# Another order of TensorE's work in the attention stage of a decoder kernel, with moved loads and stores of x

### What is the reference?

```python
def mla_attend(q_lat, q_pe, q_pos, ckv, kpe, k_pos):
    s = (jnp.einsum("bqhc,bkc->bhqk", q_lat, ckv, preferred_element_type=jnp.float32)
         + jnp.einsum("bqhr,bkr->bhqk", q_pe, kpe, preferred_element_type=jnp.float32)) * MLA_SCALE
    s = jnp.where(k_pos[None, None, None, :] <= q_pos[None, None, :, None], s, -jnp.inf)
    p = jax.nn.softmax(s, axis=-1).astype(ckv.dtype)
    return jnp.einsum("bhqk,bkc->bqhc", p, ckv)
...
# each layer: x <- LN1(ALPHA*x + W_out(sum_i sigmoid(g_i) * branch_i)); x <- LN2(ALPHA*x + ConvGatedFFN(x))
```

### What was edited?

In the loop over units TensorE now does the first half of the latent scores (groups 0 and 1), then the prompt scores (even units) or the prompt transposes (odd units), then the transposes of the unit before, then the second half of the latent scores, the rotary scores and the values. ScalarE and VectorE take the prompt copies first to match. The weighted prompt values go to bank 4 in place of bank 0, so the prompt scores, and no longer the latent scores, wait for `yb_lo`. After the loop ScalarE makes the first mix weights and three rows of X's high part before the last copy to `PT`. SyncE starts all four loads of X after the values of unit 28, ahead of the first two mix weights. The store of X between the layers is one transfer at the end in place of four along the way.

```diff
--- before.py
+++ after.py
@@ -422,18 +422,17 @@
                     fetch(l, U_IN + m, W_IN + m, D)
                 for m in range(2):
                     fetch(l, U_UQ + m, W_UQ + m, QT * 384)
-                sp.wait_ge(S["pv_mm"], CREDIT["pv_mm"] + l * NU2 + 30)
-                past(sp)
-                fetch(l, U_MIX, W_MIX, D)
-                sp.wait_ge(S["g_landed3"], 16 * NQ * landings(l, NU2 - 1))
+                sp.wait_ge(S["pv_mm"], CREDIT["pv_mm"] + l * NU2 + 29)
                 past(sp)
                 for c in range(4):
                     k = slice(2 * c, 2 * c + 2)
                     sp.dma_start(X[:, k, :], (x_save if l else x_t)[:, k, :]).then_inc(S[f"x_in{c}"], 16)
-                    if c == 1:
-                        sp.wait_ge(S["a_s_mm"], (l + 1) * 16)
-                        past(sp)
-                        fetch(l, U_MIX + 1, W_MIX + 1, D)
+                sp.wait_ge(S["pv_mm"], CREDIT["pv_mm"] + l * NU2 + 30)
+                past(sp)
+                fetch(l, U_MIX, W_MIX, D)
+                sp.wait_ge(S["a_s_mm"], (l + 1) * 16)
+                past(sp)
+                fetch(l, U_MIX + 1, W_MIX + 1, D)
                 units(l, U_MIX + 2, W_MIX + 2, 30, D)
                 sp.wait_ge(S["ol_mm"], (l + 1) * 2)
                 past(sp)
@@ -501,11 +500,6 @@
                     for half in range(2):
                         for k in range(DT):
                             add_bias(half, k)
-                            if n % 2 == 1 and k % 4 == 3:
-                                pool.wait_ge(S["n_x"], ln(n, half, k + 1))
-                                ks = slice(k - 3, k + 1)
-                                pool.dma_start(x_save[:, ks, half_of(half)], X[:, ks, half_of(half)])\
-                                    .then_inc(S["x_saved"], 16)
 
             for l in range(DEPTH):
                 for u in range(NU2):
@@ -514,7 +508,7 @@
                         pool.wait_ge(S["mask"], 1)
                         pool.wait_ge(S["n_lo"], ln(0, 1))
                     if u == 0 and l > 0:
-                        pool.wait_ge(S["x_saved"], 64 * l)
+                        pool.wait_ge(S["x_saved"], 16 * l)
                     if u == 1:
                         pool.wait_ge(S["mm_done0"], CREDIT["mm_done0"] + l * NM + M_UQ + 2)
                         pool.wait_ge(S["w_lo"], l * NU + U_UQ + 2)
@@ -535,6 +529,10 @@
                 past(pool)
                 norm(l, 2 * l, M_OUT)
                 norm(l, 2 * l + 1, M_DOWN[1])
+                if l < DEPTH - 1:
+                    pool.wait_ge(S["n_x"], ln(2 * l + 1, 1))
+                    pool.dma_start(x_save, X[:, :, :]).then_inc(S["x_saved"], 16)
+
 
         @block.scalar
         def _(act):
@@ -830,7 +828,7 @@
                 def weighted(v):
                     i, qt, q = prompt_unit(v)
                     act.wait_ge(S["a_pv"], l * 16 + v + 1)
-                    copy(YBH[:, i, q], PS[:, 0, 256:256 + P]).then_inc(S["yb_hi"], 1)
+                    copy(YBH[:, i, q], PS[:, 4, 0:P]).then_inc(S["yb_hi"], 1)
 
                 for u in range(NU2):
                     v = u // 2
@@ -840,8 +838,8 @@
                         prompt_exponentials(v)
                         exponentials(u)
                     else:
+                        second_head(v)
                         probs(u - 1)
-                        second_head(v)
                         exponentials(u)
                         weighted(v)
 
@@ -849,11 +847,11 @@
                     act.wait_ge(S[f"x_in{k // 2}"], 16 * (l + 2))
                     copy(XH[:, k, :], X[:, k, :]).then_inc(S["xr_hi"], 1)
 
-                probs(NU2 - 1)
                 weight_hi(l * NU + U_MIX)
                 act.wait_ge(S["pv_mm"], CREDIT["pv_mm"] + l * NU2 + NU2 - 1)
                 for k in range(3):
                     rows_hi(k)
+                probs(NU2 - 1)
                 act.wait_ge(S["a_turned"], (l + 1) * 32)
                 weight_hi(l * NU + U_MIX + 1)
                 act.wait_ge(S["pv_mm"], CREDIT["pv_mm"] + l * NU2 + NU2)
@@ -1263,12 +1261,11 @@
                     i, qt, q = prompt_unit(v)
                     n = max(2, qt + 1) * P
                     if v == 0:
-                        pe.wait_ge(S["kn_lo"], (l + 1) * 4)
                         pe.wait_ge(S["v_even"], (l + 1) * 2)
                         pe.wait_ge(S["v_odd"], (l + 1) * 2)
                     else:
-                        for e in range(2):
-                            pe.wait_ge(S[f"a_pt{e}"], l * 16 + v)
+                        pe.wait_ge(S["yb_lo"], l * 17 + v)
+                        pe.wait_ge(S["a_pt1"], l * 16 + v)
                     out = [PS[:, 4 + e, :] for e in range(2)]
                     half = [slice(64 * e, 64 * e + 64) for e in range(2)]
                     for e in range(2):
@@ -1296,7 +1293,7 @@
                         pe.wait_ge(S[f"a_pt{e}"], l * 16 + v + 1)
                     for k in range(qt + 1):
                         for e in range(2):
-                            mm = pe.matmul(PS[64 * e:64 * e + 64, 0, 256:256 + P],
+                            mm = pe.matmul(PS[64 * e:64 * e + 64, 4, 0:P],
                                            VT8[:, k, (2 * i + e) * VH:(2 * i + e + 1) * VH],
                                            PTB8[:, e, k * P:(k + 1) * P], start=(k == 0), stop=(k == qt))
                     mm.then_inc(S["a_pv"], 1)
@@ -1304,19 +1301,21 @@
                 pe.wait_ge(S["qs_turned"], (l + 1) * 32)
                 for u in range(NU2):
                     v = u // 2
-                    if u % 2 == 0:
-                        prompt_scores(v)
-                        if u >= 1:
-                            turn_probs(u - 1)
-                            pe.wait_ge(S["yb_lo"], l * 17 + v)
                     pe.wait_ge(S[f"g_landed{u % 4}"], 16 * NQ * landings(l, u))
                     if u == 0:
                         pe.wait_ge(S["kn_lo"], (l + 1) * 4)
-                    latent_scores(u, (0, 1, 2, 3))
+                    if u == 1:
+                        pe.wait_ge(S["v_even"], (l + 1) * 2)
+                        pe.wait_ge(S["v_odd"], (l + 1) * 2)
+                    latent_scores(u, (0, 1))
+                    if u % 2 == 0:
+                        prompt_scores(v)
+                    else:
+                        turn_prompt_probs(v)
+                    if u >= 1:
+                        turn_probs(u - 1)
+                    latent_scores(u, (2, 3))
                     rotary_scores(u)
-                    if u % 2 == 1:
-                        turn_probs(u - 1)
-                        turn_prompt_probs(v)
                     if u >= 1:
                         values(u - 1)
                     if u % 2 == 1:
@@ -1326,7 +1325,7 @@
 
                 def swap_sums():
                     pe.wait_ge(S["cmb"], l + 1)
-                    pe.wait_ge(S["a_pt0"], (l + 1) * 16)
+                    pe.wait_ge(S["yb_lo"], l * 17 + 16)
                     pe.matmul(PS[:, 4, 0:2 * DB], C["swap"], CMB[:, :, :].rearrange("p a b -> p (a b)"), start=True, stop=True)\
                         .then_inc(S["sw_mm"], 1)
 
@@ -1365,7 +1364,6 @@
                         tile_of(l, u + 3, 1, m + m1, par, kts, yh, yl,
                                 w=lambda part, k: (WH, WL)[part][1][:, (k0 + k) * P:(k0 + k + 1) * P])
 
-                pe.wait_ge(S["yb_lo"], l * 17 + 16)
                 mix_tile(0, first=True)
                 with pe.Fori(1, DT) as i:
                     mix_tile(i)
@@ -1782,7 +1780,7 @@
                 def weighted_lo(v):
                     i, qt, q = prompt_unit(v)
                     dve.wait_ge(S["yb_hi"], l * 17 + v + 1)
-                    lo(YBL[:, i, q], PS[:, 0, 256:256 + P], YBH[:, i, q]).then_inc(S["yb_lo"], 1)
+                    lo(YBL[:, i, q], PS[:, 4, 0:P], YBH[:, i, q]).then_inc(S["yb_lo"], 1)
 
                 for u in range(NU2):
                     v = u // 2
@@ -1793,8 +1791,8 @@
                         if u >= 1:
                             accumulate(u - 1)
                     else:
+                        first_head(v)
                         maximum(u)
-                        first_head(v)
                         accumulate(u - 1)
                         weighted_lo(v)
```

### What does the profiler show before the change?

The page is one execution under the profiler, slowest core; times in us unless marked ns, Lnnn a source line. Parts: engine busy times, 40 slices in busy tenths (PEclk is TensorE's granted clock), DMA queues, the critical chain, the costliest instruction groups (busy, mean ns, idle before and its releaser), DMA issues.

```text
span 2161.2 us, 43191 instructions
## 1 busy us (share of the span) xinstructions
PE 2072.7 (96%) x17502; PEld 1914.3 (89%) x17502; DVE 1185.7 (55%) x2004; ACT 799.5 (37%) x1502; POOL 404.2 (19%) x407
## 2 busy tenths in 40 slices
PE   7989999999998999999989899999999999999997
PEld 7876667999998999999989766679999889999997
DVE  4754445333478752666658444453335876436665
ACT  4333335222354431333443333352223543223334
POOL 0024552000042000000350255510001610000012
PEclk9989999999999999999999899999999999999999
DMA  7347997222432232225452399962224332312252
GB/s 257 107 146 273 353 350 273 76 87 78 148 123 88 88 104 66 78 87 174 137 193 67 136 321 355 347 241 76 80 85 155 107 98 78 107 62 85 80 191 71
DMA packets 88849, 325.69 MB, mean 151 GB/s; under 512 B 10576, under 2 KB 15568, under 8 KB 88592
## 3 DMA queue, kind: packets, MB, share of 16 engines
q1 hardware_dynamic: 46512, 169.51, 24.1%
q0 software_dynamic: 37440, 144.98, 18.4%
q10 hardware_dynamic: 4768, 9.37, 1.3%
HBM read 315.52 MB, written 7.26 MB: 149 GB/s over the span
## 4 chain that ended last, share of the span: by engine, by line
PE 86%; DVE 8%; ACT 3%; DMA 2%; issue 1%; DVEq 1%; POOL 0%; SPq 0%; ACTq 0%; POOLq 0%
PE PS L981 63%; PE PS L1229 5%; PE PS L1258 5%; DVE m_WL L1401 2%; DMA m_WS<-in_w_units 2%; PE PS L1249 1%; PE PS L1240 1%; ACT m_WH L542 1%; PE PS L1012 1%; PE PS L1283 1%; DVE m_X L1435 1%; DVE m_XS L1446 1%; PE PS L1281 1%; PE PS L1299 1%; PE PS L1290 1%
## 5 line engine op out<-in xcount | busy, mean ns | idle before, releaser
L981 PE MATMUL PS<-m_XS,m_WH 128*128 128x288 f32 x5120 | 920.1, 297 | 31.3 <-DVE m_WL L1401 18.8
L981 PEld LDWEIGHTS PS<-m_XS,m_WH 128*128 128x128 f32 x5120 | 765.9, 189 | 40.2 <-DVE m_WL L1401 22.0
L981 PE MATMUL PS<-m_XS,m_WL 128*128 128x288 f32 x2560 | 582.8, 297 | 0.0
L1401 DVE TENSOR_TENSOR m_WL<-m_WS,m_WH 128x1024 fp32r<-128x1024 f32 (+2 forms) x284 | 369.2, 1302 | 231.6 <-ACT m_WH L542 221.9
L542 ACT ACTIVATE m_WH<-m_WS 128x1024 fp32r<-128x1024 f32 (+2 forms) x284 | 315.1, 1112 | 304.7 <-PE PS L981 284.8
L981 PEld LDWEIGHTS PS<-m_XS,m_WL 128*128 128x128 f32 x2560 | 423.6, 189 | 0.0
L529 POOL DMA_INDIRECT m_RAW<-in_cache_wide,m_IDXS x256 | 241.9, 945 | 418.2 <-PE PS L1258 136.8
L472 POOL TENSOR_TENSOR m_XS<-m_X 128x288 f32<-128x288 f32 x8 | 10.6, 1327 | 1175.7 <-DVE m_X L1455 1174.7
L981 PE MATMUL PS<-m_HH,m_WH 128*128 128x288 f32 x704 | 204.0, 297 | 7.7 <-DVE m_WL L1401 7.2
L981 PE MATMUL PS<-m_HL,m_WH 128*128 128x288 f32 x704 | 203.0, 296 | 0.0
L981 PE MATMUL PS<-m_HH,m_WL 128*128 128x288 f32 x704 | 180.5, 297 | 0.0
(11 more groups left out here) (275 smaller groups left out, 2957.2 us busy)
## 6 DMA issues: line engine op xcount, KB each, us to landing
m_WS<-in_w_units SPq DMA_DIRECT2D x232, 512.0 KB
m_WS<-in_w_units SPq DMA_DIRECT2D x48, 704.0 KB
m_RAW<-in_cache_wide,m_IDXS POOLq DMA_INDIRECT x256
m_X<-in_x_t SPq DMA_DIRECT2D x6, 576.0 KB, 6.9
m_WS<-in_w_units SPq DMA_DIRECT2D x4, 576.0 KB
x_save<-m_X POOLq DMA_DIRECT2D x4, 576.0 KB, 5.6
m_X<-x_save SPq DMA_DIRECT2D x4, 576.0 KB, 6.8
out_y<-m_X SPq DMA_DIRECT2D x8, 288.0 KB, 2.2
```

What stands on the lines that cost most here:

```text
L981: mm = pe.matmul(out(half), w(part, k), x(k)[:, half_of(half)], start=(k == 0 and part == 0 and x is xh), stop=(k == last and part == 1))
L1401: return dve.tensor_tensor(out, x, hi.bitcast(F32), ALU.subtract)
```

### How long did it take before?

| | |
|---|---|
| median of 3 runs | 2161.38 us (2159.43 to 2163.09) |
| profiled execution, its own time | 2163.09 us |
| its span in the trace | 2161.2 us |
| TensorE matmuls busy | 2072.7 us (96%) |
| TensorE weight loads busy | 1914.3 us (89%) |
| VectorE busy | 1185.7 us (55%) |
| ScalarE busy | 799.5 us (37%) |
| GpSimd busy | 404.2 us (19%) |
| chain that ended last | PE 86%, DVE 8%, ACT 3%, DMA 2% |
| 155 to 370 us (attention, layer 0) | PE 208.42 us busy of 215, DMA share 0.86 |

### What happened to the run time?

Run time went up by 0.64%.

The changed kernel takes 2178.9 us (2173.5 to 2183.4) against 2164.1 us of the kernel before, a ratio of 1.0064 with a 95% interval of 1.0050 to 1.0079: 13.9 us slower (10.8 to 17.1), outside the range that the prediction gave. The 2161.4 us from which the prediction counted was the median of the first three executions; over seven it is 2164.1 us. The profiled execution of the changed kernel took 2176.2 us.

The account below looks back on a forecast made before the run. TensorE, busy for 96% of the span, was taken to bound the kernel, so only its stops count. The terms -9 - 2.9 + 14 + 2 summed to +4 us, giving 2165.5 us, range 2152 to 2175 us.

Parts of the forecast that it names:

- the new order in the loop: Attention loop over units: about 14 us of added changes, less about 9 and 2.9 us of removed waits.
- extra changes between kinds of matmuls: Loop: TensorE changes kind of work twice more per pair of units, 64 times; 11 to 17 us lost, say 14.
- what follows the loop: End of attention: last values matmuls start later, partly won back at the mix; 2 us lost over both layers.
- about 1 us per layer, 2 in all: End of attention: net loss from ScalarE making mix weights and three rows before the last copy of probabilities.
- the early load of X: End of attention: the earlier load of X was said to have slack; no cost entered the sum.
- the delay of the last values matmuls: End of attention: they start about 2.5 us later, behind mix weights (1.05 us) and three rows (1.82 us).
- ready rows: Mix stage: rows being ready wins back 1.0 us idle before the first mix matmul and some 0.6 us after.
- The single store of X: Store of X between the layers: said to have slack; no cost entered the sum.
- the values' wait for the copy: Loop: half of the next scores covers the copy of turned probabilities; about 9 us saved over both layers.
- The start of the loop: Start of attention: no longer waits for the last value copies; another 2.9 us saved.

### Why was the prediction wrong in size?

The prediction said slower, by 4 us; the kernel became 13.9 us slower. It put the new order in the loop at 2.1 us (14 us of extra changes between kinds of matmuls, less 9 and 2.9 us of waits removed) and what follows the loop at 2 us. The runs give 6.7 us for the loop with the store of X, and 7.2 us for what follows it. Both signs were right and both sizes too small; the second is explained, the first only in part. The sign of the first had some luck in it: the changes were put at 11 to 17 us, and at 11 the loop would have come out faster.

**The main cause.** It is the copy of the last probabilities, put behind other work on ScalarE at the end of attention, in a kernel that also loads X earlier there. Of the 13.9 us, 7.2 come from the order of work after the attention loop: with both parts of it put back the kernel took 6.7 us more than the one before (4.3 to 9.3 us, against 10.8 to 17.1 us with the whole change). Putting back the copy alone recovered 7.0 of them: 6.9 us more than before (4.3 to 9.7). With the whole change ScalarE makes mix weights and three rows of X ahead of the copy. TensorE then sits idle for 2.9 us in layer 0 and 3.8 us in layer 1, and the clock granted to it falls to 1.2 GHz for 3.4 us: the last 16 values matmuls take 2.5 and 3.4 us in place of 1.95. From the 30th values matmuls to a fixed matmul of the mix stage the changed kernel needs 3.4 us more than the one before in layer 0 and 2.3 us more in layer 1.

**What the late copy costs by itself is less sure.** With SyncE's order put back and the late copy kept the kernel took 9.5 us more (6.7 to 12.6), 2.8 us above the kernel with both back; in the kernel before, the late copy alone took 1.3 us (2.4 under to 5.2 over). The early load alone took 0.2 us above the kernel with both back. These intervals overlap, so it is not shown that the two moves cost more together than apart. In one trace each, over both layers, the end of attention grew by 3.7 us with the late copy, by 1.0 us with the early load, and by 6.4 us with both; what the last is above the sum of the others, 1.7 us, is no more than one wait of 1.95 us for a gather.

**The step that failed: "about 1 us per layer, 2 in all" for the late copy, and nothing for the early load of X.** The two measured 7.2 us together. The prediction had the delay of the last values matmuls right as a mechanism (2.5 us forecast; the copy alone moved late in the kernel before gave an idle of 3.2 and 2.9 us, against 0.69 us), and it had right that ready rows win most of it back. It took TensorE's speed after the idle for given. With only the copy moved in the kernel before, one layer kept its clock and lost 0.2 us, less than the 1 us forecast; the other lost the clock (0.72 over 12 us) and 3.0 us. In five of six layers with a late copy the clock fell, after idles of 2.9 to 3.8 us; the sixth kept it after 2.9 us. In the layers with the copy first the idle there was 0.7 us and the clock never fell. The Trainium skill, "TensorE: Matmul & The Clock Gate", section "HAM oscillation — how this bites in real kernels", describes this shape, a wait for data that throttles the engine so that the next piece of work starts cold; five of the six layers agree, in the changed kernel with 0.69 and 0.59 of the clock in the 4 us around it, and the sixth does not. A stop of TensorE is not paid in its own length alone.

**The slack that the earlier load of X was said to have is the other half of that step.** X is loaded while the last gathers are in flight, in a loop that keeps the DMA engines 93 to 94% busy. In layer 0 of the changed kernel TensorE waited 1.95 us for a gather, and in layer 1 the first mix weights came 0.74 us late to ScalarE, ahead of the copy, and the idle was 3.8 us in place of 2.9. With SyncE's order put back neither was left. With the copy first and the early load kept the longest wait for a gather there was 0.5 us, so the 1.95 us do not come each time. The single store of X moved the time by 1.9 us (0.9 under to 4.5 over): nothing shown.

**The terms of the loop were near, their total was not.** The prediction gave the values' wait for the copy as about 9 us saved, and the 64 extra changes between kinds of matmuls as 14 us lost. Counted from the start of one kind of work to the start of the next, over units 1 to 29 of both layers, the prompt transposes with the stop behind them fell from 24.5 to 16.9 us (7.6 saved), the latent scores cut in two grew from 103.1 to 112.4 us, and the transposes from 29.7 to 30.7 us (10.4 lost). An extra cut costs 10.4/58 = 0.18 us, not 0.22. The Trainium skill, "TensorEngine Tiling (Array Packing)", section "Key Properties", says that a change of tiling mode drains the engine; the traces agree with a stop there: the last latent matmul on 64 by 64 tiles starts 0.31 us before the first matmul of another tile shape, while inside the latent scores four start every 0.21 us. The stretch from the first to the 30th values matmuls grew by 1.5 and 1.8 us with the loop alone. The run times are higher: with the loop alone and the four stores kept, the kernel took 5.2 us more (2.8 to 7.6), and the 2.1 us of the prediction lie below that.

**The start of the loop gave nothing.** 2.9 us were to be saved at the wait for the last value copies. That wait fell to 0.9 us, but the prompt transposes of the first pair then wait 1.6 us, over both layers, for VectorE's scaling, and from the last prompt values matmul to the first latent values it takes 10.61 us per layer in place of 10.20. In the trace the first pair waits for its chain of scores, maximum, exponentials and scaling, and no longer for the copies. A wait that is removed at the head of a chain can come back at the next link.

**What stays open.** The stretches of the trace account for about 3.3 us of the loop, the runs say 5.2 us with the loop alone (2.8 to 7.6). For the whole change they account for about 9.4 of 13.9 us: 2.9 in the loop, 0.8 at its start and 5.7 at the two ends of attention. The mean granted clock was 0.9825 over 24 executions of the changed kernel and 0.9863 over 27 of the one before, which is by estimate some 8 us of TensorE at full speed, about 3.4 of them at the two ends of attention; with the loop alone and four stores it was 0.9842 against 0.9854, some 2.6 us. So more half-clock time elsewhere, in code that the change does not touch, is a likely part of the rest, but it was not isolated. The two profiled executions do not show it: there the clock is 0.983 against 0.985, some 4 us, 3.4 of them at the two ends. The new order of TensorE, the order of the copies that goes with it and the move to bank 4 were run only together.

### What carries over to other kernels?

When work is reordered around the end of a stage, look for the copy that the bottleneck engine needs next and keep it first on its engine: here some 3 us of preparation put ahead of a 0.6 us copy, together with an earlier load, cost 7.2 us where 2 were forecast. Price a stop of TensorE of about 3 us at its length less what is won back, plus the half speed that may follow, and look at the granted clock of that stretch. Cutting a run of small-tile matmuls to fill a wait pays only if the wait is longer than the new cuts: here 7.6 us of waits were filled at the price of 10.4 us.

### What was not expected of the hardware?

After an idle of 2.9 to 3.8 us TensorE's granted clock fell to half for 3.4 us in most cases (6.8 us in one), but after an idle of 2.94 us it fell in one layer and stayed up in another: the same stop has two prices. In the unchanged first part of the program the half-clock stretches also differed from one trace to the next, and the attention work began anywhere from 135.9 to 141.3 us after the start. Between the two kernels compared here this start alone differs by 3.3 us (135.9 and 139.2 us), of the 13.1 us between the spans of their traces, with no change in that code; so a difference of 2 us needs many runs.
